# Two of three attention stages turn their weights by DMA instead of on TensorE

## The chip, the cores and the metric

The kernel runs on one core of a Trainium2 chip. The metric is the device time of one execution in microseconds, the median of several runs.

## The reference, cut to what matters

A two-layer encoder over 1024 tokens of width 1024. Layer 0 mixes tokens by 8 stick-breaking heads and 8 forgetting heads of width 64, layer 1 by 16 heads over one shared latent key/value, with keys chosen by an indexer. Each mixer is followed by a residual, a layer norm, a gated feed-forward with a short convolution, and another residual and norm.

```python
def forgetting_attention(q, k, v, f_logit):            # in blocks of 128 queries
    logits = einsum(q, k) * scale + cq - cum_k          # causal mask
    p = softmax(where(mask, logits, -inf))
    return einsum('bhqs,bshd->bqhd', p, v)

def dsa_attention(q, k_lat, q_idx, k_idx, w_idx):       # keys: the 256 best of an indexer
    logits = einsum('bqhd,bqkd->bqhk', q, k_sel) * scale
    p = softmax(where(valid, logits, -inf))
    return einsum('bqhk,bqkc->bqhc', p, k_sel[..., DSA_ROPE:])

for i in range(2):
    m = mixer_sb_fox(x, ...) if i == 0 else mixer_dsa(x, ...)
    x = layer_norm(ALPHA * x + m, ...)
    x = layer_norm(ALPHA * x + conv_ffn(x, ...), ...)
```

## The kernel before

Everything is float32 in and out. For TensorE each float32 operand is split into two bf16 parts, high and low, and a product is three (or two) bf16 matmuls that add up in PSUM. The program is a row of phases; each engine has one instruction stream, written out by hand, and waits on semaphores. SyncE (SP) issues the loads in program order, ScalarE some small DMAs.

Phases in order: the opening; the heads of layer 0 in eight pairs, four stick-breaking ("sb") and four forgetting ("fox"); the output product and norm "o0"; feed-forward up; down and norm "dn0"; the indexer; the choice of keys with the query projections; the latent attention in eight pairs; "o1"; up; "dn1".

A pair is two heads of eight query blocks, so 16 steps. Step t has query block 7 - t % 8, and one key block more than that number: 8, 7, ... 1 key blocks of 128, twice. `trailing` and `steps_behind` say which step an engine works on in a slot: slot s makes the scores of step s, and later stages of earlier steps, by a lag.

*Fox pairs* (`pair_tensor`, `pair_scalar`, `pair_vector`, `pair_gpsimd_fox`). TensorE makes the scores into one of two pairs of banks (L756). VectorE takes the row maximum (L866) and its negative (L869), ScalarE the exponential with the row sum (L853), VectorE the inverse (L891), GpSimd multiplies the row by it (L936). Three slots later TensorE transposes the row block by block through an identity matrix into two PSUM banks that alternate (`Turning.turn`, L694), ScalarE copies them as bf16 high (L709), VectorE subtracts for the low part (L715). After four steps the product with the values follows (L779). In all pairs but the last, TensorE also projects the next pair's queries, keys and values between the steps (L584, L590), and GpSimd splits their weights. SP's part is two lines:

```python
        def heads_sync(sp):
            load_rest(sp, feed_qkv)
            load_first(sp, feed_o0)
```

*Latent pairs* (`latent_tensor`, `latent_scalar`, `latent_vector`). TensorE makes the scores (L2310), VectorE adds the mask of hidden keys and takes the maximum in one instruction (L2388), ScalarE the exponential (L2369). Two slots behind the scores TensorE transposes the weights (L2346); ScalarE and VectorE copy high and low (L2358, L2380) a slot later; four behind comes the product with the values (L2325). Every four steps VectorE divides by the sums (L2402), and TensorE turns the contexts of a half (L2333). The order on TensorE within a slot is scores, value products, transposes. `attend_sync` has SP load the next pair's queries, 1 MB a half. At the end of the last pair TensorE fills its slots with the first tiles of o1 (`opening_product`).

`back_and_norm` is the phase of an output product, residual and norm. The residual `x_res` (32 KB of each partition) is loaded in o0, dn0 and dn1; from dn0 to o1 it stays in place.

## Time and profile before

| | |
|---|---|
| runs | 2885.70, 2886.43, 2890.04 us; median 2886.43 |
| profiled execution | span 2882.5 us from its first to its last instruction; of its time around the span nothing is listed. The median of the runs is 3.9 us longer than the span |
| TensorE | busy 2773.1 us, 96% |
| VectorE | 1876.8 us, 65% |
| GpSimd | 1653.8 us, 57% |
| ScalarE | 1081.0 us, 38% |
| DMA | 240.57 MB, mean 83 GB/s |

Stages on the profile's clock: stick-breaking pairs to 300 us, fox pairs to 528, o0 to 657, up to 1026, dn0 to 1270, indexer to 1491, choice of keys to 1822, latent pairs to 2148, o1 to 2277, up to 2645, dn1 to the end. A busy share is an average; the chain of waits tells which engine's work ended last at each moment.

### The profile page before, as it was taken

To read this page: it belongs to the slowest core of one execution; us is meant where nothing else is said; L and a number is where in the kernel's file an instruction comes from. 1 tells how busy PE (TensorE), PEld (TensorE's weight loads), DVE (VectorE), ACT (ScalarE), POOL (GpSimd) and SP (SyncE) were. 2 spreads that over 40 slices of the span, in tenths; PEclk is the share of its full clock that TensorE was granted. 3 is DMA by queue.
4 is the path that set the end of the run, shared out by engine and by line. 5 is a ranking of instruction groups with operands and counts; after the bars stand their busy time and mean duration, and the time that the engine had idled before them with its cause. 6 is when DMAs were issued, how large, how long until landed. Compare 5 with 4: busy or idle time off the path is not lost.

```text
span 2882.5 us, 44624 instructions
## 1 busy us (share of the span) xinstructions
PE 2773.1 (96%) x16630; PEld 1456.3 (51%) x16912; DVE 1876.8 (65%) x2733; ACT 1081.0 (38%) x1765; POOL 1653.8 (57%) x918
## 2 busy tenths in 40 slices
PE   8999998899999999998899999999999999999998
PEld 4566665454444444444444444677764444444443
DVE  6777666486666674256999999677756756665042
ACT  4556555343333310014554333666653433332000
POOL 4777545336666669845347777600003566665884
PEclk9999999999999999999999999999999999999999
DMA  4222222431111143222113222211113211113322
GB/s 147 60 59 63 71 56 48 161 118 59 59 59 59 66 171 129 102 73 79 52 37 146 102 93 82 74 59 44 58 63 120 88 52 59 59 59 117 135 101 101
DMA packets 102990, 240.57 MB, mean 83 GB/s; under 512 B 42448, under 2 KB 42576, under 8 KB 102848
## 3 DMA queue, kind: packets, MB, share of 16 engines
q1 hardware_dynamic: 56352, 204.13, 19.9%
q10 hardware_dynamic: 46496, 34.48, 4.6%
q8 instruction: 97, 1.59, 0.2%
q14 instruction: 45, 0.37, 0.0%
HBM read 185.31 MB, written 31.51 MB: 75 GB/s over the span
## 4 chain that ended last, share of the span: by engine, by line
PE 85%; DVE 4%; ACT 3%; issue 3%; POOL 2%; ACTq 1%; DMA 0%; POOLq 0%; DVEq 0%
PE ps L1503 23%; PE ps L317 20%; PE ps L306 13%; PE ps L2310 6%; PE ps L584 5%; PE ps L341 3%; PE ps L2346 2%; PE ps L590 2%; PE ps L694 2%; PE ps L1830 2%; PE ps L779 2%; PE ps L756 2%; PE ps L2325 1%; PE ps L1874 1%; DVE pt_lo L715 1%
## 5 line engine op out<-in xcount | busy, mean ns | idle before, releaser
L262 POOL TENSOR_TENSOR w_hi<-w_stage,ones 128x1024 bf16<-128x1024 f32 (+1 forms) x115 | 235.1, 2044 | 137.9 <-PE ps L317 85.2
L265 POOL TENSOR_TENSOR w_lo<-w_stage,w_hi 128x1024 bf16<-128x1024 f32 (+1 forms) x115 | 262.6, 2283 | 9.0
L1320 DVE SCALAR_TENSOR_TENSOR x_res<-x_res,ps 128x1024 f32<-128x1024 f32 x32 | 39.0, 1218 | 338.1 <-PE ps L317 337.2
L317 PE MATMUL ps<-w_hi,hid_hi 128*128 128x512 bf16 x689 | 206.2, 379 | 1.6 <-POOL w_lo L265 0.8
L317 PE MATMUL ps<-w_lo,hid_hi 128*128 128x512 bf16 x690 | 206.4, 379 | 0.7
L317 PE MATMUL ps<-w_hi,hid_lo 128*128 128x512 bf16 x690 | 206.3, 379 | 0.7
L2310 PE MATMUL ps<-lat_hi,q_now 128*128 128x512 bf16 (+3 forms) x730 | 185.9, 323 | 1.2
L306 PE MATMUL ps<-xt_hi,w_hi 128*128 128x512 bf16 x598 | 179.2, 380 | 3.1 <-DVE score L1989 2.5
L306 PE MATMUL ps<-xt_hi,w_lo 128*128 128x512 bf16 x596 | 178.6, 380 | 0.8 <-issue 0.2
L306 PE MATMUL ps<-xt_lo,w_hi 128*128 128x512 bf16 x592 | 178.2, 381 | 0.8
L1503 PE MATMUL ps<-xt_lo,w_hi 128*128 128x512 bf16 x426 | 161.5, 379 | 0.5
L279 POOL TENSOR_TENSOR w_lo<-w_stage,w_hi 128x1024 bf16<-128x1024 f32 x32 | 74.7, 2340 | 151.5 <-ACT w_hi L272 151.5
L1503 PE MATMUL ps<-xt_hi,w_hi 128*128 128x512 bf16 x422 | 159.9, 379 | 0.5
L1503 PE MATMUL ps<-xt_hi,w_lo 128*128 128x512 bf16 x422 | 159.9, 379 | 0.3
L917 POOL TENSOR_TENSOR prob<-take,prob 128x1024 f32<-128x1024 f32 (+3 forms) x64 | 107.4, 1684 | 83.5 <-DVE prob L896 66.0
L2434 POOL COPY v_now_hi<-val_hi 128x512 bf16 (+1 forms) x16 | 9.8, 615 | 251.0 <-PE ps L2325 251.0
L2225 DVE MATCH_REPLACE8 score<-best,score 128x512 f32<-128x512 f32 (+4 forms) x160 | 148.9, 943 | 0.0
L1270 ACT ACTIVATE ln_rstd<-ln_rstd 128x1 f32<-128x1 f32 x32 | 6.5, 203 | 378.7 <-DVE ln_rstd L1332 378.5
L1469 POOL TENSOR_TENSOR w_lo<-w_stage,w_hi 128x1024 bf16<-128x1024 f32 x36 | 76.9, 2136 | 113.5 <-ACT w_hi L1577 113.5
L2222 DVE MAX8 best<-score 128x8 f32<-128x512 f32 (+4 forms) x160 | 140.5, 944 | 1.7
L2388 DVE CUSTOM_DVE_ANT_0 prob<-ps,hide 128x1024 f32<-128x1024 f32 (+7 forms) x128 | 96.5, 754 | 63.1 <-PE ps L2310 63.1
L936 POOL TENSOR_TENSOR prob<-prob,row_inv 128x1024 f32<-128x1024 f32 (+3 forms) x64 | 73.3, 1148 | 105.7 <-DVE row_inv L891 105.6
(295 smaller groups left out, 7873.1 us busy)
## 6 DMA issues: line engine op xcount, KB each, us to landing
w_stage<-in_l_up SPq DMA_DIRECT2D x88, 512.0 KB, 3.2
w_stage<-in_l_down SPq DMA_DIRECT2D x88, 512.0 KB, 3.2
w_stage<-in_l_o SPq DMA_DIRECT2D x32, 512.0 KB, 4.7
w_stage<-in_l_q SPq DMA_DIRECT2D x32, 512.0 KB, 5.2
q_split<-q_out SPq DMA_DIRECT2D x32, 512.0 KB, 2.6
q_now<-q_split SPq DMA_DIRECT2D x16, 1024.0 KB, 4.8
w_stage<-in_l_qkv SPq DMA_DIRECT2D x24, 512.0 KB, 3.3
x_spilled<-x_res ACTq DMA_DIRECT2D x16, 512.0 KB, 2.6
```

The lines of the kernel that those rows point to most:

```text
L262: pool.tensor_tensor(w_hi[slot][:, 0:cols], w_stage[slot][:, 0:cols], ones[:, 0:1].to_broadcast([P, cols]), ALU.mult).then_inc(w_cast[slot ...
L265: pool.tensor_tensor(w_lo[slot][:, 0:cols], w_stage[slot][:, 0:cols], w_hi[slot][:, 0:cols], ALU.subtract).then_inc(w_split[slot], 1)
L306: mm = pe.matmul(ps[:, bank + h, :], w, a[:, k, h * HALF:(h + 1) * HALF], start=(first and k == k0 and m == 0), stop=(last and k == k1 - 1 ...
L317: mm = pe.matmul(ps[:, bank + h, :], a[:, k, rows], w[slot][:, h * HALF:(h + 1) * HALF], start=(k == 0 and m == 0), stop=(k == tiles - 1 a ...
L341: mm = pe.matmul(ps[:, bank + h, cols], w, a[:, k, h * HALF + cols.start:h * HALF + cols.stop], start=(k == 0 and m == 0), stop=(k == KT - ...
L584: mm = pe.matmul(ps[:, bank, :], w, a[:, u, h * HALF:(h + 1) * HALF], start=(u == 0 and m == 0), stop=(u == KT - 1 and m == 2))
L917: pool.tensor_tensor(prob[t % 4][:, 0:n], take[t % 4][:, 0:n], prob[t % 4][:, 0:n], ALU.mult).then_inc(s_wsb, 1)
L1503: mm = pe.matmul(ps[:, bank, :], wk[:, k * P:(k + 1) * P], ak[:, k, :], start=(k == 0 and q == 0), stop=(k == 3 and q == 2))
L2222: dve.max(best[:, c, :], cells[c]).then_inc(s_top, 1)
L2225: dve.match_replace(cells[c], best[:, c, :], cells[c], TAKEN_SCORE).then_inc(s_rep, 1)
L2310: mm = pe.matmul(ps[:, 2 * (t % 2) + c // 512, 0:w], a, b, start=(kt == 0 and m == 0), stop=(kt == 1 and m == 2))
L2388: dve.tensor_tensor_reduce(prob7[t % 4][:, 0:n], banks(2 * (t % 2))[:, 0:n], hide[:, at_of[i]:at_of[i] + n], 1.0, 3.0 * MASKED, ALU.add, A ...
```

## The change

In fox and latent pairs the weights are split into bf16 high and low while they still have queries on the partitions: ScalarE copies the float32 row to the high part, VectorE subtracts for the low part. Both lie in one buffer, `split` or `split7`, for each key block 128 columns high and 128 low. One DMA transpose, issued by SP, then turns all blocks of a step, high and low, into `turned` or `pt7`. In fox pairs ScalarE's copy multiplies by the inverse of the row sum as well, so GpSimd only splits weights there. The stick-breaking pairs keep the transposes on TensorE. In latent pairs the value product stands five slots behind the scores instead of four.

SP's loads in the fox pairs are written out between the turns. The four split buffers of the latent stage lie on `x_res`; dn0 therefore stores the normalized rows to `x_kept` from ScalarE's queue, and o1 loads them as the other norms do. The core of the diff:

```diff
+        turned = [room("turned0", [P, TB, 2, 512], BF16), room("turned1", [P, TB // 2, 2, 512], BF16)]
...
+        SPLIT_AFTER = 2
...
+        def split_views(t):
+            n = (query_block(t) + 1) * P
+            pair = split[t % 4][:, 0:query_block(t) + 1, :, :]
+            return take[t % 4][:, 0:n].rearrange("p (j n) -> p j n", n=P), pair[:, :, 0, :], pair[:, :, 1, :]
+
+        def split_step(pair, slot, kind, prev):
+
+            k, p, t = trailing(pair, slot, kind, prev, SPLIT_AFTER)
+            return (p, t) if k == "fox" else (None, None)
...
+        def fox_hi(act, pair, t):
+            src, hi, _ = split_views(t)
+            if isinstance(pair, int) and pair == FIRST_FOX and t < 4:
+                act.wait_ge(turning.made, turning.prob_free(pair, t))
+            else:
+                act.wait_ge(s_turn[t % 4], turned_through(pair, t) - 16)
+            act.wait_ge(s_ri, STEPS * (pair - FIRST_FOX) + t + 1)
+            act.activation(hi, src, ACT.Copy, scale=row_inv[:, t % 4:t % 4 + 1]).then_inc(s_fhi, 1)
+
+        def fox_lo(dve, pair, t):
+            src, hi, lo = split_views(t)
+            dve.wait_ge(s_fhi, STEPS * (pair - FIRST_FOX) + t + 1)
+            dve.scalar_tensor_tensor(lo, src, row_inv[:, t % 4:t % 4 + 1], hi, ALU.mult, ALU.subtract).then_inc(s_flo, 1)
+
+        def fox_turn(sp, pair, t):
+
+            m, g, qs = query_block(t) + 1, t % 8 // 4, query_block(t) % 4 * P
+            sp.wait_ge(s_flo, STEPS * (pair - FIRST_FOX) + t + 1)
+            if t % 4 == 0:
+                sp.wait_ge(s_pv, 4 * pair + t // 4 - 1)
+            sp.dma_start_transpose(turned[g][:, 0:m, :, qs:qs + P].rearrange("p j a n -> p (j a) n"),
+                                   split[t % 4][:, 0:m, :, :].rearrange("p j a n -> p (j a n)")
+                                   ).then_inc(s_turn[t % 4], 16)
...
+                        if k_of == "sb":
+                            pe.wait_ge(turning.lo, BATCHES * p + batches_through(4 * group + 3))
+                        else:
+                            for b in range(4):
+                                pe.wait_ge(s_turn[b], turned_through(p, 4 * group + b))
...
-                elif kind_then == "fox":
-                    turning.turn(pe, p, t, s_wfox, STEPS * (p - N_SB // 2) + t + 1)
...
+                p, at = split_step(pair, slot, kind, prev)
+                if at is not None:
+                    fox_hi(act, p, at)
...
+                        act.wait_ge(s_flo, STEPS * (pair - FIRST_FOX) + t - 3)
+                    act.activation(take[t % 4][:, 0:n], banks(2 * (t % 2))[:, 0:n], ACT.Exp, scale=SB_SCALE,
...
-                n = (query_block(t) + 1) * P
-                w = prob[t % 4][:, 0:n]
-                pool.wait_ge(s_ri, STEPS * own + t + 1)
-                pool.tensor_tensor(w, w, row_inv[:, t % 4:t % 4 + 1].to_broadcast([P, n]), ALU.mult).then_inc(s_wfox, 1)
...
         def heads_sync(sp):
-            load_rest(sp, feed_qkv)
-            load_first(sp, feed_o0)
+            for pair in range(1, FIRST_FOX + 2):
+                for n in range(3):
+                    load_piece(sp, feed_qkv, n, pair)
+            for n in range(2):
+                load_piece(sp, feed_qkv, n, FIRST_FOX + 2)
+            qkv_then = {(FIRST_FOX, 4): (2, 2), (FIRST_FOX, 8): (0, 3), (FIRST_FOX, 13): (1, 3), (FIRST_FOX + 1, 4): (2, 2)}
+            o_then = {(FIRST_FOX + 1, 8): 0, (FIRST_FOX + 1, 10): 3, (FIRST_FOX + 1, 13): 1, (FIRST_FOX + 2, 4): 2}
+            for pair in range(FIRST_FOX, N_PAIRS):
+                for t in range(STEPS):
+                    fox_turn(sp, pair, t)
+                    if (pair, t) in qkv_then:
+                        n, further = qkv_then[pair, t]
+                        load_piece(sp, feed_qkv, n, pair + further)
+                    if (pair, t) in o_then:
+                        load_piece(sp, feed_o0, o_then[pair, t], 0)
...
+                    if store_x is not None:
+                        act.dma_start(store_x[:, b, :], x_res[:, b, :]).then_inc(s_kept, 16)
...
+        split7 = [low(f"split7_{b}", [P, TB, 2, P], BF16) for b in range(4)]
...
+        pt7 = [room(f"pt7_{b}", [P, TB, 2, P], BF16) for b in range(4)]
...
+        SPLIT_LAG, PV_LAG, SCALE_LAG, CTX_LAG = 2, 5, 6, 7
...
-                    pe.wait_ge(t_lo, BATCHES * p + batches_through(t))
+                    pe.wait_ge(t_tn[t % 4], lat_turned_through(p, t))
                     for j in range(i + 1):
-                        for m, (a, v) in enumerate(((pt7_hi, 0), (pt7_hi, 1), (pt7_lo, 0))):
-                            mm = pe.matmul(ps[:, quad_bank(t), i * 64:(i + 1) * 64], a[t % 4][:, j, :], v_now[hh][v][:, j, :],
+                        for m, (a, v) in enumerate(((0, 0), (0, 1), (1, 0))):
+                            mm = pe.matmul(ps[:, quad_bank(t), i * 64:(i + 1) * 64], pt7[t % 4][:, j, a, :], v_now[hh][v][:, j, :],
...
-                p, t = steps_behind(pe, pair, slot, kind, prev, SUMS_LAG)
-                if t is not None:
-                    if prev is None and t == 0:
-                        pe.wait_ge(s_vl, VAL_CHUNKS)
-                    pe.wait_ge(t_ex, STEPS * p + t + 1)
-                    for n, j0, m in batch_list(t):
-                        wait_if(pe, t_lo, BATCHES * p + n - 1)
-                        for j in range(m):
-                            mm = pe.transpose(ps[:, 5 + n % 2, j * P:(j + 1) * P],
-                                              prob7[t % 4][:, (j0 + j) * P:(j0 + j + 1) * P], ident[:, :])
-                        mm.then_inc(t_tn, 1)
...
+                p, t = steps_behind(act, pair, slot, kind, prev, SPLIT_LAG)
                 if t is not None:
-                    wait_if(act, t_pv, STEPS * p + t - 3)
-                    for n, j0, m in batch_list(t):
-                        hi, _, src = turned_views(t, n, j0, m)
-                        act.wait_ge(t_tn, BATCHES * p + n + 1)
-                        act.activation(hi, src, ACT.Copy).then_inc(t_hi, 1)
+                    src, hi, _ = lat_split_views(t)
+                    wait_if(act, t_tn[t % 4], lat_turned_through(p, t) - 16)
+                    act.wait_ge(t_ex, STEPS * p + t + 1)
+                    act.activation(hi, src, ACT.Copy).then_inc(t_hi, 1)
...
+                p, t = steps_behind(dve, pair, slot, kind, prev, SPLIT_LAG)
                 if t is not None:
-                    for n, j0, m in batch_list(t):
-                        hi, lo, src = turned_views(t, n, j0, m)
-                        dve.wait_ge(t_hi, BATCHES * p + n + 1)
-                        dve.tensor_tensor(lo, src, hi, ALU.subtract).then_inc(t_lo, 1)
+                    src, hi, lo = lat_split_views(t)
+                    dve.wait_ge(t_hi, STEPS * p + t + 1)
+                    dve.tensor_tensor(lo, src, hi, ALU.subtract).then_inc(t_lo, 1)
...
+                    wait_apart(dve, (t_qk, 1), (t_qk, STEPS * pair + t + 1), (t_lo, STEPS * pair + t - 3))
...
+            def turn(pair, t):
+                m = query_block(t) + 1
+                wait_if(sp, t_pv, STEPS * pair + t - 3)
+                sp.wait_ge(t_lo, STEPS * pair + t + 1)
+                sp.dma_start_transpose(pt7[t % 4][:, 0:m, :, :].rearrange("p j a n -> p (j a) n"),
+                                       split7[t % 4][:, 0:m, :, :].rearrange("p j a n -> p (j a n)")
+                                       ).then_inc(t_tn[t % 4], 16)
+
             for r in range(4):
                 sp.wait_ge(s_qst[r], 16 * feed_q.iters)
-            with sp.Fori(1, N_PAIRS) as pair:
-                for h in range(2):
-                    sp.wait_ge(t_qk, STEPS * (pair - 1) + 8 * (h + 1))
-                    load_q(h, pair)
+            for pair in range(N_PAIRS):
+                for t in range(STEPS):
+                    if t in (6, 14) and pair + 1 < N_PAIRS:
+                        h = t // 8
+                        sp.wait_ge(t_qk, STEPS * pair + 8 * (h + 1))
+                        load_q(h, pair + 1)
+                    turn(pair, t)
+            sp.wait_ge(s_kept, 16 * TB)
```

## Rows read from the trace of the kernel before

**Rows 1.** The page: busy time of each engine, and the granted TensorE clock.

```profile
PE 2773.1 (96%) x16630; PEld 1456.3 (51%) x16912; DVE 1876.8 (65%) x2733; ACT 1081.0 (38%) x1765; POOL 1653.8 (57%) x918
PEclk9999999999999999999999999999999999999999
```

**Rows 2.** Stretches: length, PE, PEld, DVE, ACT, POOL busy, clock, DMA share, GB/s.

```profile
300.00:355.00 55.00, 51.86 (x443) 35.19 (x448) 34.67 (x82) 30.87 (x70) 29.69 (x21) 1.00 0.23 56
355.00:411.00 56.00, 52.79 (x419) 34.02 (x422) 33.69 (x77) 28.32 (x63) 28.66 (x20) 1.00 0.25 58
...
467.00:528.00 61.00, 44.60 (x338) 29.89 (x341) 40.93 (x102) 34.84 (x81) 32.93 (x26) 0.94 0.11 22
528.00:657.00 129.00, 127.46 (x638) 63.31 (x652) 79.72 (x91) 46.79 (x67) 48.90 (x20) 1.00 0.43 164
1822.00:2148.00 326.00, 320.45 (x3498) 231.48 (x3544) 236.02 (x655) 198.87 (x468) 39.33 (x45) 1.00 0.13 45
2148.00:2277.00 129.00, 127.14 (x637) 63.17 (x648) 80.53 (x92) 46.25 (x67) 50.27 (x20) 1.00 0.36 131
```

**Rows 3.** Chain of waits, 1862 to 2103 us, shares by line.

```profile
by line: PE ps L2310 54.9%; PE ps L2346 21.9%; PE ps L2325 13.1%; DVE pt_lo L2380 3.5%; ACT pt_hi L2358 3.0%; PE ps L2333 2.3%; issue 1.2%
```

**Rows 4.** Chain of waits, 355 to 467 us.

```profile
by line: PE ps L584 36.8%; PE ps L694 15.1%; PE ps L590 13.2%; PE ps L756 12.2%; PE ps L779 10.8%; DVE pt_lo L715 3.8%; DVE row_max L866 2.7%; PE ps L759 1.8%; issue 1.8%; ACT pt_hi L709 0.9%; ACT prob L853 0.4%; DVE neg_max L869 0.3%; ACTq
```

**Rows 5.** Chain of waits, 467 to 528 us.

```profile
by line: PE ps L779 14.6%; PE ps L694 12.8%; POOL prob L936 12.0%; PE ps L756 10.0%; issue 8.9%; PE ps L590 8.8%; POOL w_hi L262 6.1%; DVE row_max L866 6.1%; DVE pt_lo L715 5.4%; POOL w_lo L265 2.7%; DVE ps L879 2.3%; DVE mix_lo L885 2.3%; 
```

**Rows 6.** Stretch of six latent pairs, columns as in rows 2.

```profile
1862.00:2103.00 241.00, 237.61 (x2623) 172.87 (x2658) 177.72 (x494) 147.44 (x350) 14.09 (x24) 1.00 0.16 55
```

**Rows 7.** Groups by shape, VectorE, 1862 to 2103 us; columns as the page's part 5.

```profile
L2380 DVE TENSOR_TENSOR pt_lo<-ps,pt_hi 128x512 bf16<-128x512 f32 x72 | 48.6, 688 | 17.3 <-ACT pt_hi L2358 16.7
L2388 DVE CUSTOM_DVE_ANT_0 prob<-ps,hide 128x1024 f32<-128x1024 f32 x13 | 15.9, 1225 | 18.2 <-PE ps L2310 18.2
...
L2380 DVE TENSOR_TENSOR pt_lo<-ps,pt_hi 128x384 bf16<-128x384 f32 x25 | 13.8, 553 | 2.2 <-issue 2.1
L2388 DVE CUSTOM_DVE_ANT_0 prob<-ps,hide 128x896 f32<-128x896 f32 x12 | 13.1, 1092 | 6.5 <-PE ps L2310 6.5
L2388 DVE CUSTOM_DVE_ANT_0 prob<-ps,hide 128x768 f32<-128x768 f32 x12 | 11.5, 958 | 12.6 <-PE ps L2310 12.6
...
L2380 DVE TENSOR_TENSOR pt_lo<-ps,pt_hi 128x256 bf16<-128x256 f32 x24 | 10.0, 415 | 0.0
L2388 DVE CUSTOM_DVE_ANT_0 prob<-ps,hide 128x640 f32<-128x640 f32 x12 | 9.8, 820 | 1.5 <-PE ps L2310 1.5
...
L2380 DVE TENSOR_TENSOR pt_lo<-ps,pt_hi 128x128 bf16<-128x128 f32 x24 | 6.9, 287 | 0.0
```

**Rows 8.** Groups by shape, ScalarE, 1862 to 2103 us.

```profile
L2358 ACT ACTIVATE pt_hi<-ps 128x512 bf16<-128x512 f32 x72 | 41.7, 596 | 45.4 <-PE ps L2346 45.4
```

**Rows 9.** Groups by shape, 657 to 1026 us (feed-forward up).

```profile
L1666 DVE TENSOR_TENSOR hid_lo<-conv,hid_hi 128x1024 bf16<-128x1024 f32 x20 | 28.7, 1436 | 2.2 <-ACT hid_hi L1569 2.2
...
L1569 ACT ACTIVATE hid_hi<-conv 128x1024 bf16<-128x1024 f32 x20 | 21.1, 1057 | 29.0 <-DVE conv L1662 29.0
```

**Rows 10.** DMA queues: packets, MB, share of 16 engines' span.

```profile
q1 hardware_dynamic: 56352, 204.13, 19.9%
q10 hardware_dynamic: 46496, 34.48, 4.6%
```

**Rows 11.** DMA issues: count, KB each, median us to landing.

```profile
q_split<-q_out SPq DMA_DIRECT2D x32, 512.0 KB, 2.6
q_now<-q_split SPq DMA_DIRECT2D x16, 1024.0 KB, 4.8
...
v_both<-nv_lo ACTq DMA_DIRECT2D x16, 128.0 KB, 2.5
```

**Rows 12.** Line 2420, the query loads: issue time in ns, min, median, max.

```profile
L2420 SPq DMA_DIRECT2D q_now<-q_split x14: 373/373/393, 1840.9 to 2099.7; - x14
```

**Rows 13.** Tile x_res, 528 to 657 us: issue of a store from ScalarE.

```profile
L1281 ACTq DMA_DIRECT2D x_spilled<-x_res x8: 326/327/370, 596.2 to 637.2; - x8
```

More of the change, by code:

```diff
@@ L524, in program, with weight_buffer @@
         stay = [low(f"stay{b}", [P, SEQ], F32) for b in range(2)]
-        prob = [low(f"prob{b}", [P, SEQ], F32) for b in range(2)]
+        def weight_buffer(place, b):
+            pair = sb(f"split{b}", [P, TB, 2, P], BF16, place.at)
+            return place(f"prob{b}", [P, SEQ], F32), pair
+        weights = [weight_buffer(low, b) for b in range(2)]
         assert low.at <= arena
@@ L529, in program @@
         mix_lo = room("mix_lo", [P, KT, SEQ], BF16)
-        prob += [room(f"prob{b}", [P, SEQ], F32) for b in range(2, 4)]
+        weights += [weight_buffer(room, b) for b in range(2, 4)]
+        prob, split = [w[0] for w in weights], [w[1] for w in weights]
         take += [room(f"take{b}", [P, SEQ], F32) for b in range(2, 4)]
@@ L851, in pair_scalar @@
                     act.wait_ge(s_nm, STEPS * (pair - N_SB // 2) + t + 1)
-                    act.wait_ge(turning.made, turning.prob_free(pair, t))
-                    act.activation(prob[t % 4][:, 0:n], banks(2 * (t % 2))[:, 0:n], ACT.Exp, scale=SB_SCALE,
+                    if isinstance(pair, int) and pair == FIRST_FOX and t < 4:
+                        act.wait_ge(s_wsb, STEPS * pair + t - 3)
+                    else:
+                        act.wait_ge(s_flo, STEPS * (pair - FIRST_FOX) + t - 3)
+                    act.activation(take[t % 4][:, 0:n], banks(2 * (t % 2))[:, 0:n], ACT.Exp, scale=SB_SCALE,
                                    bias=neg_max[:, t % 4:t % 4 + 1],
```

83 lines of the change are left out of this document (46 added, 37 removed).

## Prediction, made before the change was run

> **What bounds the kernel now.** I began with the busy shares: TensorE is busy for 96% of the span, VectorE for 65%, GpSimd 57%, ScalarE 38%, and the granted clock is full in every slice [rows 1]. So time can only be won where TensorE does less. The table of stretches says where the change lies [rows 2]: the four pairs of forgetting heads (300 to 528 us, the last one with the run-out of the stage) and the eight pairs of latent heads (1822 to 2148 us). In the latent stage TensorE is busy for 320.5 of 326 us, VectorE 236.0, ScalarE 198.9, DMA 13%. In the fox pair at 355 us it is 52.8 of 56 us; in the last one, which has no projection to fill it, only 44.6 of 61.
>
> Next I read the chain of waits over the six latent pairs of 1862 to 2103 us [rows 3]: scores (L2310) 54.9%, PE transposes (L2346) 21.9%, products with the values (L2325) 13.1%, the two copies out of PSUM 3.5% and 3.0%. A pair lasts 241 / 6 = 40.2 us; 8.8 us of it are transposes and 2.6 us are PE held by the two transposed banks. Over two fox pairs [rows 4] the transposes have 15.1% of 112 us, 8.5 us a pair, with 2.6 us more on the two copies. In the last fox pair [rows 5] the transposes have 12.8%, the scaling on GpSimd 12.0%, and the o-weight splits that stand before it in GpSimd's order 8.8%.
>
> **Part by part.** *Transposes on TensorE go.* A pair has 16 steps with 8 to 1 key blocks, twice 36, so 72 transposes. The 12 pairs lose 864 of them; the 288 of the stick-breaking pairs stay. In the chain they cost 8.8 us per latent and 8.5 per fox pair. What is late next in a latent pair: TensorE alone would need 40.2 - 8.8 - 2.6 = 28.8 us. VectorE needs 177.7 / 6 = 29.6 us [rows 6], so it becomes the longer of the two.
>
> *The split moves from PSUM to SBUF.* VectorE's subtraction is now one instruction a step instead of one or two. Before, a pair has 12 of 688, 4 of 553, 4 of 415 and 4 of 287 ns: 13.3 us [rows 7]. These lie on 153 ns + 1.044 ns per column, so 16 instructions would take 12.1 us. The nearest row with an SBUF source is 1436 ns for 1024 columns, with GpSimd busy beside it [rows 9]; by that ratio to the line's 1222 ns it is 14.2. I take no change, 29.6 us a pair, with -1.2 and +0.9 as the ends. ScalarE's copy goes from 596 ns per 512 columns [rows 8] to 1057 per 1024 [rows 9]; ScalarE is at 147.4 / 6 = 24.6 us [rows 6] and doesn't bind. The fox copy also takes the row's inverse as its scale, which removes GpSimd's scaling; of the fox stretches read here only the last pair has that in its chain [rows 5].
>
> *The turns.* Each step issues one DMA of 64 KB per key block (128 x 128 in bf16, high and low), 64 to 512 KB, 72 x 65,536 = 4.72 MB a pair. The trace has no transposing DMA, so I bound it. From below: the load queue moves 204.13 MB in 19.9% of 16 engines' span [rows 10], 356 GB/s together, 13.3 us a pair. From above: a block is read in rows of 128 elements, 256 bytes. If each costs what a packet of the small-packet queue does (4.6% of 16 x 2882.5 us over 46,496 packets = 45.6 ns [rows 10]), 18,432 of them over 16 engines take 52.5 us. Below nothing isn't possible, since each byte is moved in addition. I take the lower end with a landing time, since the row nearest in bytes and partitions, 512 KB out of an SBUF tile, lands in 2.6 us [rows 11]. SP's issue is 0.37 us for the query load [rows 12], 6 us a pair, on a queue idle but for two loads.
>
> The waits this adds: ScalarE's copy waits until the turn of four steps before has landed, with the next exponential behind it; TensorE's product waits for the turn of five steps before. Between the subtraction and the product lie about two to three steps, 5 to 6 us in a mean pair, but only some 3 us where the steps are smallest, against 2.6 us and queueing. SP's turns stand behind the 1 MB query loads (4.8 us to landing [rows 11]). I take 1 us a pair for both; if the cover is gone, it is rival B.
>
> *A latent pair after:* 29.6 us for VectorE, plus the part of its waits that two nearly equal engines keep. It now waits 38.8 us in six pairs for scores of the four largest steps [rows 7], 6.5 a pair; I keep half, 3.2. With 1.0 for the turns: 33.8 us. That is 40.2 - 33.8 = 6.4 us saved, times 8: -51 us.
>
> *Fox pairs* last (467 - 300) / 3 = 55.7 us before the last one [rows 2]. Three lose 8.4 us each (the first has stick-breaking blocks of its run-in still on TensorE), -25. VectorE at 34.7 us and ScalarE at 29 us stay under the 47 that are left. The last pair could lose 12.8 + 12.0 + 8.8 = 33.6% of 61 us, 20.5 us; VectorE is busy for 40.9 us of it, so I take half, -10, and +3 for the last turn in the run-out: -7. SP's loads of qkv and o weights are now between turns; they wait for splits that GpSimd makes sooner without its scaling, so no turn is held.
>
> *The residual is stored and read back,* since the split buffers lie on it. Eight stores on ScalarE's queue at 0.33 us [rows 13] in the second norm, 2.6 us at most, +1 taken. The reload at the third norm is what the first norm does already, and both last 129 us [rows 2]: nothing. The wait for the stores comes 550 us after them: nothing. The latent run-out is one step longer and ends with a turn: +2; the o products cover the rest.
>
> Sum: -51 - 25 - 7 + 1 + 2 = -80 us on the profiled span of 2882.5: 2802.5. The median of the runs, 2886.43, is 3.9 above that span, which I add: 2806 us.
>
> **The rivals.**
>
> A. *The turns are the bound (slower).* Place: SP's queue in both stages. At 52.5 us a pair, plus 5.9 us for 2.1 MB of queries at 356 GB/s, a latent pair takes 58.4: 467 against 326 us, +141. A fox pair has 52.5 + 4.4 (1.57 MB of weights) = 56.9 against 55.7, +4 for three; the last one -3. Total +142: 3028 us. It decides from about 44 us a latent pair on, where it has used up the 32 us from the fox pairs, so below 4.72 / (44 - 5.9) = 124 GB/s of turning. For it: 256-byte pieces, each spread over 128 partitions, are unlike any large load here. Against: 1024 packets of 128 bytes land in 2.5 us [rows 11], so small pieces pass faster than 45.6 ns when they come close together.
> The Trainium skill speaks both ways here. VectorE: DVE Perf Modes, section The three transpose paths, gives 1309 ns for a 128 x 128 bf16 block by DMA and 390 on TensorE; 144 blocks one after another would be 188 us a pair, an estimate by that page, and A many times dearer. Advanced Engine Details and Errata, section X-Bar Transpose (TRN2), has such DMAs as fast as plain ones, 350 to 400 GB/s, which is 13.5 us a pair at 350. No run here shows either.
>
> B. *The turns keep up, but land late.* The latent pair stands at 37.5 us (three waits of some 1.2 us more), -21, and the fox pairs save 21: -40, 2846 us. For it: the cover is thinnest at the small steps. Against: in a fox pair three steps are 10 us.
>
> C. *VectorE is the full bound.* 30.5 us with the dear subtraction and all of its 6.5 us of waits kept: 37.0 a pair, -25, and -25 from fox and the rest: 2836 us. For it: it is already at 29.6. Against: its waits are for TensorE, which gets faster.
>
> D. *Nothing is won:* the time goes from transposes to waits for turns, at about 44 us a pair: 2886 us.
>
> **How the numbers follow.** Forecast 0.49, A 0.32, B 0.08, C 0.06, D 0.05. Three runs before lie within 0.2%, which I take as what can be told from no change. Faster is forecast, B and C, 0.63; same is D, 0.05; slower is A, 0.32. The forecast's own range is 2775 to 2850: the full 11.4 us a latent pair can't be reached past VectorE's 29.6, which alone would give -85 there. The unknown price of a turn spreads A from 2893 to 3100; with 3000 as the upper end about 0.13 of A is left out, and some 0.05 below 2775.
>
> **What would show it.** The transposes on TensorE fall from 1152 to 288. The latent stage ends near 275 us with VectorE busy over 85% of it; a turn lands in under 5 us; products with the values wait seldom. Fox pairs last about 47 us. The norm after the latent stage stays at 129 us. A shows as turns landing in over 8 us, SP's queue never idle and TensorE waiting for them, perhaps below the full clock. C shows as VectorE without idle time. The prediction is wrong above all if a pair's turns take over 34 us.

## The result, and the profile after

Before 2887.71 us (median of 4 runs, 2885.70 to 2890.04), after 2856.20 (4 runs, 2855.70 to 2859.37). The ratio is 0.9892 with a 95% interval of 0.9880 to 0.9904: 31 us won, where the forecast was 80. The profiled execution has a span of 2854.1 us.

The page after, as [rows 1] and [rows 10]; TensorE has lost 62 us of busy time, and its clock is below full in the stretch of the heads. The load queue has 228,480 packets more, about 19,000 for each of the twelve changed pairs.

```profile
PE 2711.3 (95%) x16048; PEld 1364.3 (48%) x16048; DVE 1883.4 (66%) x2637; ACT 1093.4 (38%) x1669; POOL 1593.6 (56%) x854
PEclk9999999899999999999999999999999999999999
...
q1 hardware_dynamic: 284832, 264.97, 32.2%
q10 hardware_dynamic: 47648, 38.68, 5.2%
```

The stretches, with the columns of [rows 2]: four of the fox pairs' stage, the first latent pair, and some six latent pairs.

```profile
300.00:355.00 55.00, 46.19 (x337) 27.33 (x335) 35.34 (x70) 30.12 (x56) 13.07 (x7) 0.94 0.68 131
355.00:411.00 56.00, 47.14 (x360) 27.38 (x358) 37.91 (x73) 29.58 (x57) 12.65 (x6) 0.95 0.76 137
411.00:467.00 56.00, 49.55 (x394) 30.46 (x392) 38.77 (x77) 30.14 (x58) 8.18 (x4) 0.96 0.79 148
467.00:528.00 61.00, 37.12 (x232) 20.94 (x233) 44.81 (x93) 37.99 (x76) 13.06 (x6) 0.72 0.68 126
1823.00:1862.00 39.00, 32.80 (x317) 19.10 (x315) 32.31 (x66) 26.38 (x49) 28.19 (x19) 0.91 0.66 130
1862.00:2080.00 218.00, 197.86 (x2249) 123.42 (x2246) 171.08 (x450) 152.60 (x304) 22.73 (x24) 1.00 0.90 192
```

Read the last line against [rows 6]: TensorE is busy for 91% of the time where it was 99%, VectorE for 78% instead of 74%, the DMA engines for 90% instead of 16%. From the first score of the latent stage to the last it takes 286.0 us instead of 316.4. A pair in the middle, from its first score to that of the next pair, takes 35.4 us instead of 39.9; the first two take 38.6 and 36.9, and the granted clock is 0.91 in the first. From the last score to the last transposed block of the norm behind it there are 117.4 us, before 116.1.

In the fox stretches TensorE is busy for 46 to 50 us of 55 or 56, at a clock of 0.94 to 0.96, where it was at 52 to 53 us at full clock. Its work has shrunk and the idle time has grown by about as much. From first score to first score, the first three fox pairs take 60.6, 60.9 and 58.2 us, before 59.9, 60.4 and 60.0. The scores of all eight pairs of heads, first to last, take 467.1 us, before 464.6; a run below with the old heads has 469.8, so two profiles can't settle a few us here, and the times over several runs do.

The chain of waits over the six latent pairs, to be set beside [rows 3], and one half pair of it (the longest pieces):

```profile
by line: DMA pt<-split 45.8%; PE ps L2391 41.8%; PE ps L2408 10.8%; PE ps L2416 1.3%; issue 0.4%
...
1969.73 2.72 PE ps L2391 x12
1972.88 2.27 PE ps L2391 x12
1975.51 1.95 PE ps L2391 x12
1977.72 0.47 PE ps L2416 x4
1978.36 4.43 DMA pt<-split
1983.05 3.71 DMA pt<-split
1986.81 0.70 PE ps L2408 x18
```

The 21.9% of transposes and 6.5% of copies are gone, and turns have 45.8%. Half a pair is the scores of the three large steps (L2391), then 8.1 us in two turns, then a product (L2408).

The turns of the latent stage, then those of the fox pairs: issue on SP (min, median, max in ns), who waited for them (us, times; PEld is TensorE's weight load, PE its matmul), and from issue to landing.

```profile
L2496 SPq DMA_TRANSPOSE pt<-split x128: 1167/1414/2712, 1833.2 to 2114.1; - x128
...
  PEld ps L2408: 38.2, 48
  PE ps L2408: 25.6, 43
...
DMA to landing us min/median/max: 2.3/3.8/6.5
```

```profile
L770 SPq DMA_TRANSPOSE turned<-split x64: 1168/1330/3835, 311.7 to 526.9; - x64
...
DMA to landing us min/median/max: 2.3/3.8/10.2
```

### The profile page after: what moved, and what is told of

It is laid out like the page before. It is cut to its first block, busy times and chain, and to the rows that moved or that the text cites. A ratio compares the mean times of both kernels' runs of the same rounds, so it can differ in the third digit from the quotient of the medians.

```text
span 2854.1 us, 42546 instructions
## 1 busy us (share of the span) xinstructions
PE 2711.3 (95%) x16048; PEld 1364.3 (48%) x16048; DVE 1883.4 (66%) x2637; ACT 1093.4 (38%) x1669; POOL 1593.6 (56%) x854
## 4 chain that ended last, share of the span: by engine, by line
PE 79%; DVE 5%; DMA 5%; issue 3%; ACT 3%; ACTq 2%; POOL 1%; POOLq 0%; DVEq 0%; SPq 0%
PE ps L1574 23%; PE ps L317 20%; PE ps L306 14%; DMA pt<-split 5%; PE ps L592 4%; PE ps L2391 4%; PE ps L341 4%; PE ps L598 2%; PE ps L832 2%; PE ps L1902 2%; PE ps L1946 1%; ACTq L655 1%; PE ps L805 1%; PE ps L2408 1%; DVE prob L956 1%
## 5 line engine op out<-in xcount | busy, mean ns | idle before, releaser
L2391 PE MATMUL ps<-lat_hi,q_now 128*128 128x512 bf16 (+3 forms) x768 | 198.8, 328 | 4.7 <-DVE row_max L2456 4.7
L306 PE MATMUL ps<-xt_hi,w_lo 128*128 128x512 bf16 x608 | 180.8, 379 | 0.0
L1574 PE MATMUL ps<-xt_hi,w_lo 128*128 128x512 bf16 x432 | 163.7, 379 | 0.0
L2440 ACT ACTIVATE prob<-prob,neg_max 128x1024 f32<-128x1024 f32 (+7 forms) x128 | 98.7, 771 | 66.9 <-DVE neg_max L2460 65.9
```

The source lines that it names most:

```text
L306: mm = pe.matmul(ps[:, bank + h, :], w, a[:, k, h * HALF:(h + 1) * HALF], start=(first and k == k0 and m == 0), stop=(last and k == k1 - 1 ...
L1574: mm = pe.matmul(ps[:, bank, :], wk[:, k * P:(k + 1) * P], ak[:, k, :], start=(k == 0 and q == 0), stop=(k == 3 and q == 2))
L2391: mm = pe.matmul(ps[:, 2 * (t % 2) + c // 512, 0:w], a, b, start=(kt == 0 and m == 0), stop=(kt == 1 and m == 2))
L2440: act.activation(prob7[t % 4][:, 0:n], prob7[t % 4][:, 0:n], ACT.Exp, scale=DSA_SCALE, bias=neg_max[:, t % 4:t % 4 + 1], accum_out=sum7[:, ...
```

## Experiments

Each time stands with the kernel before on the same chip. "Latent scores" is from the first to the last score (its weight load) of that stage in the profiled execution, "pair" the mean time from a pair's first score to the next one's, over the third to the seventh pair. The kernel before has 316.4 and 39.9 us.

| run | what it is | median us | ratio to before, 95% | latent scores us | pair us |
|---|---|---|---|---|---|
| after | the change | 2856.20 | 0.9892 (0.9880 to 0.9904) | 286.0 | 35.4 |
| e1_lat_only | latent part alone | 2862.36 | 0.9901 (0.9886 to 0.9917) | 288.9 | 35.6 |
| e2_fox_only | fox part alone | 2882.89 | 0.9982 (0.9973 to 0.9991) | 316.2 | 39.9 |
| e3_lat_half | e1, half the bytes | 2851.36 | 0.9862 (0.9847 to 0.9877) | 277.6 | 34.0 |
| e5_lat_half_two | e3, two products of three | 2847.35 | 0.9864 (0.9847 to 0.9880) | 274.8 | 33.6 |
| e6_lat_half_nosub | e3, subtraction cut | 2820.41 | 0.9760 (0.9744 to 0.9776) | 254.4 | 31.2 |
| e16_lat_nosub | after, subtraction cut | 2854.78 | 0.9881 (0.9865 to 0.9898) | 281.7 | 33.8 |
| e17_lat_noq | after, queries cut | 2855.41 | 0.9886 (0.9869 to 0.9902) | 286.3 | 35.4 |
| e12_lat_buf | after, 8 turn buffers | 2855.31 | 0.9878 (0.9861 to 0.9894) | 286.6 | 35.4 |
| e9_lat_first | after, maximum first | 2883.86 | 0.9987 (0.9977 to 0.9996) | 311.7 | 38.8 |
| e13_lat_pool | after, subtraction on GpSimd | 2864.26 | 0.9912 (0.9896 to 0.9929) | 294.5 | 36.1 |
| e14_lat_pool_buf | e13 with 8 turn buffers | 2864.57 | 0.9912 (0.9895 to 0.9928) | 295.5 | 36.3 |
| e4_fox_pool | e2, copies by GpSimd | 2879.89 | 0.9966 (0.9953 to 0.9979) | | |
| e7_fox_lag | e2, products later | 2885.67 | 0.9991 (0.9981 to 1.0000) | | |
| e10_fox_lag_pool | e4 and e7 | 2870.76 | 0.9947 (0.9928 to 0.9966) | | |
| e8_fox_half | e2, half the bytes | 2876.07 | 0.9955 (0.9939 to 0.9972) | | |
| e15_best_lag | after with e4 and e7 | 2845.35 | 0.9850 (0.9834 to 0.9867) | 288.8 | 35.5 |
| e18_best_buf | e15 with 8 turn buffers | 2846.44 | 0.9861 (0.9844 to 0.9877) | 287.6 | 35.6 |
| e11_all | e15 with e9 | 2873.22 | 0.9955 (0.9942 to 0.9967) | 315.6 | 39.0 |

### Which part gave what

e1 keeps the old heads, e2 the old latent pairs. One place of each edit, against the changed kernel:

```diff
 # e1, pair_tensor
+                elif kind_then == "fox":
+                    turning.turn(pe, p, t, s_wfox, STEPS * (p - N_SB // 2) + t + 1)
 ...
 # e2, latent_tensor
-                    pe.wait_ge(t_tn[t % 4], lat_turned_through(p, t))
+                    pe.wait_ge(t_lo, BATCHES * p + batches_through(t))
 ...
```

> Only the latent stage is changed; fox pairs as before. Theory: the latent stage gave the whole gain (its stage 326 to about 294 us) and the fox change cost about 5 us (first accumulation of the first norm at 567.8 us instead of 562.9), so this kernel is at about 2851 us, 5 us below the changed kernel. Rival: the fox change pays somewhere behind its stage, then this is at 2860 us or above.

> Only the fox pairs are changed; latent stage as before. Theory: no gain, 2888 to 2893 us, since ScalarE's DMA issues and the turns' landing take what the transposes gave. Rival (the prediction's own step): three pairs of 47 us, 2856 us.

By the medians e1 gives 26 us and e2 5 us (by the ratios 29 and 5; e1's four runs lie between 2855 and 2864). Within that noise they add up to the 31 of the whole change. e1 came out where its rival had it, but the profiles don't show where e2's 5 us arise: from the first score of the fox pairs to the last e2 takes 220.8 us, before 223.4, and from there to the first sum of the norm 48.1, before 45.5. That stays open. The forecast had 48 (with the residual and the run-out) and 32. The latent part is half of what was expected; the fox part is almost missing.

### The fox pairs

In the whole change ScalarE waits for its own issues, and TensorE for ScalarE. From the waits, 300 to 467 us (engine, line, what it waited for: us, times, longest):

```profile
ACT take L910 <- issue: 20.5, 6, 7.0
...
DVE split L762 <- ACT split L757: 15.1, 12, 6.6
PEld ps L805 <- ACT take L910: 12.5, 2, 6.5
PE ps L805 <- ACT take L910: 11.5, 2, 6.0
```

ScalarE issues the copies of queries, keys and values between its steps. The whole change has them land later too (300 to 528 us; in this stretch of the kernel before, all of these copies landed in 2.3 to 2.6 us):

```profile
v_both<-nv_hi ACTq DMA_DIRECT2D x8, 128.0 KB, 4.2
v_both<-nv_lo ACTq DMA_DIRECT2D x8, 128.0 KB, 4.3
turned<-split SPq DMA_TRANSPOSE x64, 3.8
q_ext<-nq_hi ACTq DMA_DIRECT2D x7, 128.0 KB, 4.8
```

e4 moves these copies to GpSimd, which no longer scales weights there:

```diff
+                if t == 0:
+                    make_current_qk(pool, 1, pair, g_cur)
+                    load_cum(pool, 1, pair, g_cur)
+                if t == 1:
+                    make_current_v(pool, 0, pair, g_curv)
 ...
```

> As the kernel with the fox change alone, but the copies of queries, keys and values for the fox pairs are issued by GpSimd, which is idle there, not by ScalarE. Theory: ScalarE is held some 7 to 10 us a pair while it issues them behind the turns, so the fox pairs get to 48 to 50 us and the kernel to about 2868 us. Rival: the turns' landing holds the pairs; then it stays at 2885 to 2893 us.

2880: 3 us beside e2, far less than expected. ScalarE's wait for its issues is gone there, and TensorE waits for turns instead: 7.2 us over 300 to 467 us, and in the chain the turns rise to 9.4%. e7 gives the products two more slots of cover against that:

```diff
-TURN_LAG = {"sb": 3, "fox": 3}
+TURN_LAG = {"sb": 3, "fox": 5}
-                    elif slot == 6:
+                    elif slot == (6 if prev == "sb" else 8):
```

> The forgetting heads' part alone, with the value products of a group (and what follows them) two slots later, and the copy of the second head's values at slot 8 instead of 6. Theory L (the products wait in TensorE's order for turns that land 4 to 10 us after their issue, and the scores behind them come late): the two slots give some 7 us of cover at each of four groups, so 10 to 20 us less than the 2883 of that part alone: 2865 to 2873. Rival S (the longer row of ScalarE and VectorE steps from score to split sets it): 2878 to 2888. Rival R (the later products hold turns, copies and the run-out): 2888 or more.

2886, no gain. The waits for turns are gone, but now the projections wait, since ScalarE waits 4.7 us for a copy that hasn't landed and still has 9.0 us of issues. So each edit uncovers the other's wait, and e10 makes both:

> The forgetting heads' part alone with both covers at once: GpSimd issues the copies of queries, keys and values for these pairs (alone 2880), and the value products stand two slots later (alone 2886, of a session in which the kernel before ran 1.3 us longer). Theory C (each cover alone only shows the other wait: later products leave TensorE waiting for copies, copies by GpSimd leave it waiting for turns): 2862 to 2872. Rival S (the order of ScalarE and VectorE from score to split sets the pair): 2876 to 2886.

2871, in the range expected: 18 us under before (by the ratios 15), and 12 (by the ratios 10) under e2, while the single edits gave 4.6 and -2.6 by theirs. TensorE's waits over 300 to 467 us in e10:

```profile
PE ps L593 <- DVE nq_lo L652: 8.3, 4, 3.1
PE ps L599 <- DVE nv_lo L652: 6.2, 3, 2.3
PE ps L847 <- DVE mix_lo L957: 3.8, 3, 1.3
PE ps L593 <- DVE nk_lo L652: 1.2, 2, 0.9
```

No wait for a turn or for ScalarE's exponential is left; all 19.5 us are for VectorE. Its second and third fox pair take 54.5 and 53.2 us. Its stretch at 355 us:

```profile
355.00:411.00 56.00, 49.78 (x421) 30.92 (x426) 44.71 (x81) 33.45 (x64) 24.23 (x24) 1.00 0.78 148
```

VectorE is busy for 44.7 of 56 us, 33.7 before [rows 2]. That VectorE holds the rest is read from these waits, not tested by a run of its own.

e8 asks the other way round whether the bytes cost, and turns the high half alone (the low half isn't used):

```diff
-            sp.dma_start_transpose(turned[g][:, 0:m, :, qs:qs + P].rearrange("p j a n -> p (j a) n"),
+            sp.dma_start_transpose(turned[g][:, 0:m, 0, qs:qs + P],
 ...
```

> The forgetting heads' part alone, with only the high half turned (the low half is not used; the product takes the high half twice). The split is unchanged. Theory L or any theory by which the bytes of the turns cost (queueing of turns and copies behind each other): 8 to 15 us less than 2883: 2868 to 2875. Rival S: 2879 to 2885.

2876: 8 us under e2 by the ratios, just short of what was expected. So late turns and copies cost something like 8 to 10 us, whichever way they are relieved.

### The latent pairs: bytes, VectorE or TensorE

e3 turns only the high half (the product takes it twice; high and low lie in separate halves of the buffer there):

```diff
-                sp.dma_start_transpose(pt7[t % 4][:, 0:m, :, :].rearrange("p j a n -> p (j a) n"),
+                sp.dma_start_transpose(pt7[t % 4][:, 0, 0:m, :],
 ...
```

> As the kernel with the latent change alone, but only the high half of the weights is turned and the third product uses it again: left out is the turn of the low half; every other instruction stays. Theory: the DMA engines' time for turns (about 11 us a half pair plus 3 us of query load) sets the latent pair; with half of it the pair falls from 36 to about 31 us and the kernel to about 2813 us, with TensorE no longer waiting for turns. Rival: VectorE (28.5 us busy a pair) and the chain through the three engines set it; then it stays within 5 us of 2851.

2851, 11 us under e1, a fraction of what I expected if the bytes alone set the pair. Its turns as in the change's list above; TensorE hardly waits for them:

```profile
L2428 SPq DMA_TRANSPOSE pt<-split x128: 1119/1206/2402, 1840.1 to 2111.1; - x128
...
  PEld ps L2340: 6.9, 11
  PE ps L2340: 6.1, 12
```

So with the turns out of the way something else holds the pair at 34.0 us. Two cuts on top of e3 tell what: e5 leaves out the product with the low values (TensorE), e6 most of VectorE's subtraction for the low half, which e3 doesn't use.

```diff
 # e5
-                        for m, (a, v) in enumerate(((0, 0), (0, 1), (0, 0))):
+                        for m, (a, v) in enumerate(((0, 0), (0, 1))):
 ...
 # e6
-                    dve.tensor_tensor(lo, src, hi, ALU.subtract).then_inc(t_lo, 1)
+                    dve.tensor_tensor(lo[:, 0:1, :], src[:, 0:1, :], hi[:, 0:1, :], ALU.subtract).then_inc(t_lo, 1)
```

> The latent part of the change alone, with only the high half of the weights turned and with two of the three products left out down to two (high by high values, high by low values). Beside the run with the high half alone (2851 us) it removes 72 of 216 product matmuls a pair, which stand 25 to 29 ns apart, so 1.8 to 2.1 us of TensorE's time a pair and nothing of another engine's. Theory T (TensorE's own work is about 32 us a pair, not the 28.8 of the prediction, and sets the pair): 15 us less, 2836. Rival V (VectorE and its order set the pair): 2847 to 2853. Rival D (the turns that are left set it): 2847 to 2853.

> The latent part alone, high half turned, and VectorE's subtraction for the low half cut to the first 128 columns of each step (the low half isn't used). VectorE loses some 7 us a pair. Theory T: only TensorE's waits for the row maximum and the context go, 1.2 + 0.6 us a pair, so 5 to 14 us less than 2851: 2837 to 2846. Rival V: VectorE at 28 us with its waits sets 34.7, so the pair falls by 3 us or more: below 2830. Rival D: 2847 to 2853.

e5: 2847, the same ratio as e3. e6: 2820, a further 30 us by the ratios, of which the latent scores show 23. So my theory that TensorE's own work sets the pair fell: VectorE does, once turns are cheap. With both out of the way the chain of e6 shows what is third, TensorE, at 31.2 us a pair:

```profile
by line: PE ps L2323 67.8%; PE ps L2340 14.9%; DMA pt<-split 4.4%; PE ps L2348 3.5%; DVE prob L2388 3.3%; DVE split L2382 2.0%; issue 1.8%; DVE ctx L2402 1.3%; DVE inv L2398 0.5%; DVE neg_max L2392 0.3%; DVE row_max L2388 0.1%; DVEq L107 0.
```

That left open which of turns and VectorE binds when both are whole. e16 makes e6's cut with all turns (the rest of the low half stays zero, cleared once by GpSimd). e17 cuts the query loads of later pairs to 32 KB (old queries are used again):

```diff
 # e16: e6's line, and
 ...
+                pool.memset(split7[b][:, :, :, :], 0.0).then_inc(s_zero, 1)
 ...
 # e17
-                sp.dma_start(q_now[h][:, :, :, :],
+                sp.dma_start(q_now[h][:, :, 0, 0:64],
 ...
```

> The changed kernel with all turns, but VectorE's latent subtraction cut to the first 128 columns of each step (the rest of the low half stays zero). VectorE loses some 7 us a pair and nothing gets later, other than with the subtraction on GpSimd. Theory D (turns with 28.8 us and queries with 5.3 us of the DMA engines hold the pair at 36 us whatever VectorE does): 2850 to 2857. Theory V (VectorE sets it; with half the bytes the same cut gave 31 us): 2822 to 2835.

> The changed kernel with the query loads of the second to eighth latent pairs cut from 1 MB to 32 KB a half (the old queries are used again); waits and order are the same. Theory D (queries and turns share one time): 5.3 us of DMA time a pair go, so the pair falls to the 34.7 us that it has with half the turns: 2842 to 2848. Theory V: 2853 to 2858.

e16 at 2855 is only 3 us under the change by the ratios, where the same cut had given 30. But this run has a cost of its own at the start: ScalarE waits for GpSimd's clearing, and the first latent pair takes 44.2 us instead of 38.6.

```profile
1831.13 7.04 POOL L2521 MEMSET split<- 128x2048 bf16 x4
...
1838.31 1.28 ACT L2440 ACT_TABLE_LOAD   x1 [11.97 <-issue]
```

The pairs in the middle show what the cut is worth. With all turns it takes 35.4 us to 33.8, with half of them 34.0 to 31.2. Halving the turns gives 1.6 us a pair with VectorE whole (35.6 to 34.0) and 2.6 with it cut (33.8 to 31.2). So neither binds alone: each counts whether the other is whole or not, and together they give 4.4. In the chain over 1862 to 2070 us in e16 turns still have 27.8%, where the change has 45.8%:

```profile
by line: PE ps L2391 59.5%; DMA pt<-split 27.8%; PE ps L2408 11.9%; PE ps L2416 1.4%; issue 1.2%
```

e17 at 2855 contradicts the rest of theory D: the queries' bytes don't matter. Its DMA view over 36 us, a little more than a pair (40 equal slices: busy tenths, GB/s; then the queue):

```profile
DMA  0006999999999992703000099999999999562030
GB/s 0 0 0 131 214 192 220 216 204 213 209 211 211 180 199 39 146 0 73 0 0 0 11 213 218 195 218 195 229 206 223 199 215 178 110 118 58 0 73 0
...
q1 hardware_dynamic: 19488, 4.79, 70.5%
```

The DMA engines are idle for some 30% of this stretch and full at about 210 GB/s for most of the rest: one burst of turns in each half. TensorE still waits for them, 24.8 us (42 times) as against 25.6 (43). So it is not the total of bytes. The trace of the change shows where it waits (medians of five middle pairs): the products of the three largest steps of each half start 0.04 us after their turn has landed, 3.7 to 4.5 us after its issue; those of the other steps start 1.4 to 4.4 us after the landing. Five slots behind, the products of the large steps stand among the scores of the short ones. In e3 the largest turn lands in 3.05 us instead of 4.4, and nearly all of that wait is gone. Whether a turn's issue (1.8 of these 4.4 us) or its packets make its time wasn't separated.

Two edits were to break a supposed loop. e12 gives the turns eight buffers, so that a turn needn't wait for the product of four steps before:

```diff
-        pt7 = [room(f"pt7_{b}", [P, TB, 2, P], BF16) for b in range(4)]
+        pt7 = [place(f"pt7_{b}", [P, TB, 2, P], BF16) for b, place in enumerate((room, low) * 4)]
 ...
-                wait_if(sp, t_pv, STEPS * pair + t - 3)
+                wait_if(sp, t_pv, STEPS * pair + t - 7)
 ...
```

> The changed kernel with eight buffers for the turned latent weights instead of four (four of them in the room of the residual), so that a turn no longer waits for the product of four steps before. In the changed kernel SP's queue waits 79.6 of 218 us for these products, and in the run with the maximum first, where turns start later, the stage grew by 26 us. Theory B (product, turn and product of four steps later form a loop that sets the pair together with the turn's flight): 2842 to 2850. Rival V (VectorE's work where the steps are small sets it): 2852 to 2858.

2855, nothing: the buffers weren't it. The 79.6 us that the waits of SP's queue put down to products were no hold: e12 has 78.6 there too, with that wait eight steps back. e9 puts VectorE's maximum ahead of its subtraction, which moves down as it is:

```diff
                 if kind:
                     t, i = slot, query_block(slot)
 ...
+                p, t = steps_behind(dve, pair, slot, kind, prev, SPLIT_LAG)
+                if t is not None:
+                    src, hi, lo = lat_split_views(t)
+                    dve.wait_ge(t_hi, STEPS * p + t + 1)
+                    dve.tensor_tensor(lo, src, hi, ALU.subtract).then_inc(t_lo, 1)
                 p, t = steps_behind(dve, pair, slot, kind, prev, SCALE_LAG)
```

> The changed kernel, with VectorE's order in a latent slot turned round: the masked maximum of step t and its negative first, then the subtraction of step t-2. No instruction more or less. Theory O (a latent pair is the sum over its slots of the longer of TensorE and VectorE, since the scores wait for the maximum of two steps before, and only two banks of scores lie between): the maximum comes up to 1.2 us sooner in slots 2 to 6, so TensorE can run ahead; 1 to 2 us a pair, 2840 to 2848 against 2856 for the changed kernel. Rival D (the turns' bytes keep the pair at 36 us): 2852 to 2858. Rival L (the subtraction, so the turn, so the product comes later): 2858 to 2866.

2884: my theory O was wrong in sign, and rival L right in sign, with 10 us as its upper end. The same instructions cost 28 us, nearly all that the change had won. The maximum takes 1.2 us, but ahead of the subtraction it also has VectorE wait for the scores: measured from the end of ScalarE's copy, the subtraction ends 1.5 to 1.7 us later than in the change for the three largest steps of a half, and up to 4.3 us later for the short ones. TensorE waits 50.0 us for turns instead of 25.6:

```profile
  PE ps L2408: 50.0, 38
```

With e3 and e16, which shorten it, this is the evidence that with whole turns the time from split to landed turn at the large steps sets the pair. e13 and e14 fit: GpSimd does the subtraction,

```diff
-                    dve.tensor_tensor(lo, src, hi, ALU.subtract).then_inc(t_lo, 1)
+                        pool.wait_ge(t_hi, STEPS * p + t + 1)
+                        pool.tensor_tensor(lo, src, hi, ALU.subtract).then_inc(t_lo, 1)
```

> The changed kernel with the latent subtraction on GpSimd, which is idle there (2.14 us per 1024 columns for the like operation, so 19.5 us a pair, and each turn up to 1 us later); its value copies and the first o1 splits go between. VectorE falls from 28.5 to about 16.5 us a pair. Theory V (VectorE's subtraction delays the maxima and so the scores): the pair falls to what turns and TensorE allow, 33 to 34 us: 2832 to 2842. Theory B (the loop of turn and product sets it, and turns start later): 2856 to 2885.

> Both edits: subtraction on GpSimd, eight buffers. Theory V and B each alone can be half of it; if both waits are out of the way, TensorE's 32 us with the turns (28.8 us of the DMA engines, 34 with the queries) leave 33 to 34 us a pair: 2828 to 2840. If it stays at 2850 or more, the bytes of the turns and queries on one queue are the bound.

and although VectorE is left idle half of the time in e14 (98.97 of 200 us), both take 2864: GpSimd needs 2137 ns per 1024 columns where VectorE needs 1215, so the turns are later again. e14's expectation would have put that down to the bytes of turns and queries, which e17 excludes for the queries.

### Versions

e15 adds the two covers of the fox pairs to the whole change, e18 the eight buffers to that, e11 the maximum first; their edits are those above.

> The changed kernel with the two covers of the forgetting heads (copies issued by GpSimd, products two slots later), which took 12 us from that part alone. If the parts add: 2842 to 2849. If the latent stage or the one semaphore set shared by both turns undoes it: 2852 to 2858.

> The version with the two covers of the forgetting heads (2845) and eight buffers for turned latent weights (3 us less or nothing by its own run): 2839 to 2847.

> The changed kernel with all three edits: maximum before subtraction in the latent slots, copies of the forgetting pairs by GpSimd, products there two slots later. If the parts add: 2856 less what the other two runs of this call gain against the changed kernel and against the forgetting part alone. Theories O and C together: 2828 to 2840. Rivals D and S: 2850 to 2858.

e15 at 2845 us beats both kernels: 44 us under before, 11 under the change, as the parts added. e18 is no better. e11 carries e9's loss and lies above both its ranges. A longer lag from turn to product in the latent pairs, with the eight buffers, is what the runs point to; it wasn't tried.

## Why the prediction was wrong, step by step

*What held.* Direction; TensorE's transposes (1152 to 288); VectorE's work, 28.2 us a latent pair in the middle, for 29.6; the subtraction from SBUF takes 1215 ns per 1024 columns there, so "I take no change" was right for this stage. The norm behind the latent stage is as long as before, and the residual's store is lost in the rest.

*The price of a turn failed first.* I bounded it by 13.3 and 52.5 us of DMA time a pair and took the lower end, "with a landing time". In e17, with almost only turns on the queue, it is 0.705 x 36 = 25.4 us, nearly twice that. The full bursts run at some 210 GB/s. The Trainium skill, Advanced Engine Details and Errata, section X-Bar Transpose (TRN2), expects 350 to 400 GB/s; this trace stays 40% below its lower figure. Issue on SP takes 1.41 us, not the 0.37 taken from a plain load [rows 12], and the largest turns land 4.4 us after their issue, where the prediction had 2.6 and queueing.

*The term "1 us a pair for both" failed with it.* TensorE waits 25.6 us for turns in eight pairs, 3.2 a pair; the 2.2 us more cover the 1.6 by which a pair in the middle, at 35.4, is longer than 33.8. Over eight pairs that is 13 of the 21 us by which the latent stage missed (30 us won for 51); the rest lies in the first two pairs, and in the length before, 39.9 us a pair and not 40.2. Rival B, turns that keep up but land late, was the mechanism there: it had 37.5 a pair and 2846 us, and I gave it 0.08, because in the fox pairs three steps are 10 us. Its sizes were no better: the latent pair is nearer to the forecast's, and the fox pairs gave 5 us for its 21. It also had the place only in part: the cover is too thin for the turns of the largest steps, not of the smallest. Later turns (e9) cost 28 us.

*VectorE's waits.* I kept half of the 38.8 us. All stayed (38.6 us):

```profile
L2456 DVE CUSTOM_DVE_ANT_0 prob<-ps,hide 128x1024 f32<-128x1024 f32 x13 | 15.9, 1224 | 25.8 <-PE ps L2391 25.8
...
L2450 DVE TENSOR_TENSOR split<-prob,split 128x1024 bf16<-128x1024 f32 x12 | 14.6, 1215 | 0.0
L2456 DVE CUSTOM_DVE_ANT_0 prob<-ps,hide 128x896 f32<-128x896 f32 x12 | 13.1, 1091 | 12.8 <-PE ps L2391 12.8
```

This is the same loss seen from VectorE: the scores come late because the products before them wait for turns. But rival C, VectorE as the bound, isn't empty either: e16's cut of VectorE's work wins 1.6 us a pair. By another slip TensorE's own work was put at 28.8 us a pair. I had taken the 2.6 us of PSUM copies in the chain as time that TensorE was held; in e6, where TensorE has 86% of the chain, a pair takes 31.2. This didn't set the result, but it left the forecast's 33.8 only 2.6 us of room.

*The fox pairs failed most*, 5 us for the 32 forecast. The step was "VectorE at 34.7 us and ScalarE at 29 us stay under the 47 that are left" and "no turn is held": busy sums, where order decides. The runs put in its place copies and turns that land late for each other (10 to 12 us with both covers); for the rest VectorE is read from the waits, and not shown. The 47 itself came from a wrong length. 300 to 467 us isn't three pairs: from first score to first score they take 59.9 to 60.4 us before, not 55.7, and the two that gain in e10 come to 54.5 and 53.2. The granted clock in these stretches fell to 0.94 to 0.96, and to 0.72 in the last, as TensorE had gaps.

*The chances.* With 0.49 on a forecast whose dearest term sat at one end of a range of four to one, the middle of that range had no case. Rival A, at the other end, was wrong too. Rival C's sum takes 25 us for the fox pairs and the rest, where the forecast's own terms make 29.

## What to carry to other kernels

Price a new kind of transfer at the middle of its bounds until a run has shown it, and ask for its time to landing at the steps whose product has the least cover, not for its share of a mean step. Where two terms lie on one path, taking one away shows only a part: it needs all four corners (35.4 us a pair; 34.0 with turns halved, 33.8 with VectorE cut, 31.2 with both), read from pairs in the middle of the stage, since a run's own extra cost can hide in the kernel's time. Work that leaves the busiest engine is won only so far as everything that must now land before its next wait still does; here two covers that each gave little gave 10 us together.

## What the runs showed of the hardware that I had not expected

A turn is not a plain DMA here: some 210 GB/s in full bursts (e17), 1.41 us of issue and 3.8 us to landing (medians of the change), where the plain 1 MB load before takes 0.37 us of issue [rows 12] and 4.8 to landing [rows 11].

VectorE's fox subtraction now reads two SBUF tiles, and its times go with GpSimd's. VectorE and GpSimd in the whole change, from 420 us (start us, us, engine, line):

```profile
422.07 1.88 DVE L762 SCALAR_TENSOR_TENSOR split<-take,row_inv,split 128x256 bf16<-128x256 f32 x1
...
425.09 1.09 DVE L923 TENSOR_REDUCE row_max<-ps 128x1 f32<-128x896 f32 x1 [1.06 <-PE ps L808]
...
426.63 1.43 DVE L762 SCALAR_TENSOR_TENSOR split<-take,row_inv,split 128x128 bf16<-128x128 f32 x1 [0.27 <-ACT split L757]
...
429.90 0.96 DVE L923 TENSOR_REDUCE row_max<-ps 128x1 f32<-128x768 f32 x1 [0.55 <-PE ps L808]
...
430.96 1.28 DVE L762 SCALAR_TENSOR_TENSOR split<-take,row_inv,split 128x1024 bf16<-128x1024 f32 x1
```

```profile
421.55 2.12 POOL L970 TENSOR_TENSOR w_lo<-w_stage,w_hi 128x1024 bf16<-128x1024 f32 x1
423.63 2.08 POOL L262 TENSOR_TENSOR w_hi<-w_stage,ones 128x1024 bf16<-128x1024 f32 x1
425.79 2.13 POOL L265 TENSOR_TENSOR w_lo<-w_stage,w_hi 128x1024 bf16<-128x1024 f32 x1
```

256 and 128 columns take longer than 1024 do, when GpSimd is at work: the first ends at 423.95, GpSimd's instruction at 423.67; the second at 428.06 and 427.92. The row maximum between them reads PSUM and ends at 426.18, in the middle of GpSimd's instruction; its 1.09 us for 896 columns go with the 0.96 that 768 columns take at 429.90, with GpSimd idle. The Trainium skill, SBUF — State Buffer, section SBUF: two separate sides, says that VectorE with two SBUF inputs and a GpSimd instruction that reads SBUF take their common port by turns, each for a whole instruction; the trace agrees. Before, the subtraction read PSUM and one SBUF tile.
